# Down projection: its loads issued with a limit of 2048 on a row's piece

### What does this kernel compute?

```python
h = rmsnorm(x, pre_mix_g[l])
proj = jnp.einsum('bsd,de->bse', h, w_in[l])
...                                                    # two mixers, out projection, residual
h = rmsnorm(x, pre_ffn_g[l])
gu = jnp.einsum('bsd,df->bsf', h, w_ffn_in[l])         # 4096 -> 2 * 11008
g, up = jnp.split(gu, 2, axis=-1)
f = jnp.einsum('bsf,fd->bsd', jax.nn.silu(g) * up, w_ffn_out[l])   # 11008 -> 4096
x = x + rmsnorm(f, post_ffn_g[l])
```

### Which lines change?

The `dma_start` of gated quarters, of weight quarters and of tail weights gets `max_dma_last_dim=2048`: a row, which lies contiguous on both sides, is issued in pieces of about 2 KB in place of one run. What is loaded, from where, to where, by which engine and after which wait stays as it is. The loads of the tail activations, and all others of the kernel, are left alone.

```diff
@@ act_load (gated quarters, a row is 19 * 512 bfloat16)
-        e.dma_start(out=aop(g, RAW[g][q]).rearrange("p (k n) -> p k n", n=512), in_=ascr[h, :, k0:k0 + DM, :]).then_inc(
+        e.dma_start(out=aop(g, RAW[g][q]).rearrange("p (k n) -> p k n", n=512), in_=ascr[h, :, k0:k0 + DM, :],
+                    max_dma_last_dim=2048).then_inc(
             aq_in[q].sem, aq_in[q].step)
@@ b_load (weight quarters, a row is 19 * 256 float32, cast to bfloat16)
-        e.dma_start(out=BQ[q], in_=w_fo[P // 8, P % 8, int(q[0]) - 1, int(q[1]) - 1]).then_inc(
+        e.dma_start(out=BQ[q], in_=w_fo[P // 8, P % 8, int(q[0]) - 1, int(q[1]) - 1],
+                    max_dma_last_dim=2048).then_inc(
             bq_in[q].sem, bq_in[q].mark(P))
@@ wc_load (tail weights, a row is 10 * 512 float32, cast to bfloat16)
-            e.dma_start(out=wc_blk(c, 0, TL), in_=w_ft[c]).then_inc(wc_in[c].sem, wc_in[c].mark("wc"))
+            e.dma_start(out=wc_blk(c, 0, TL), in_=w_ft[c], max_dma_last_dim=2048).then_inc(wc_in[c].sem, wc_in[c].mark("wc"))
             return
-        e.dma_start(out=wc_blk(c, 0, 9), in_=w_ft[c][:, :9 * 512]).then_inc(wc_in[c].sem, wc_in[c].mark("wc0"))
-        e.dma_start(out=wc_blk(c, 9), in_=w_ft[c][:, 9 * 512:]).then_inc(wc_in[c].sem, wc_in[c].mark("wc"))
+        e.dma_start(out=wc_blk(c, 0, 9), in_=w_ft[c][:, :9 * 512], max_dma_last_dim=2048).then_inc(wc_in[c].sem, wc_in[c].mark("wc0"))
+        e.dma_start(out=wc_blk(c, 9), in_=w_ft[c][:, 9 * 512:], max_dma_last_dim=2048).then_inc(wc_in[c].sem, wc_in[c].mark("wc"))
```

### What did one profiled run look like?

How to read it: one execution, slowest core, us unless ns; L and a number is a source line. 1 busy time by engine, 2 the same in 40 slices (tenths; PEclk the granted TensorE clock), 3 DMA queues, 4 the chain that set the end, 5 groups by cost and what they waited for, 6 DMA issues and landing times.

```text
span 5160.0 us, 70640 instructions; the slowest of 8 cores (5135.8 to 5160.0 us)
## 1 busy us (share of the span) xinstructions
PE 4860.5 (94%) x27034; PEld 2639.5 (51%) x27328; DVE 2230.7 (43%) x2932; ACT 1220.6 (24%) x1889; POOL 941.0 (18%) x577
## 2 busy tenths in 40 slices
PE   4999999999899779999999999999998899999968
PEld 2444444444344334444444444444444788888844
DVE  4322166666221444443443443443443545554426
ACT  5553277777322330011011011011010000000003
POOL 0000000000000003334334334334332000000015
PEclk8999999999999889999999999999999999999989
DMA  7786433333755675555555555555555655867789
GB/s 208 151 172 149 83 67 58 58 56 57 178 115 112 185 225 101 98 102 95 98 102 94 99 102 94 99 103 93 99 103 129 130 123 116 207 151 157 159 213 308
DMA packets 178543, 651.30 MB, mean 126 GB/s; under 512 B 46498, under 2 KB 85410, under 8 KB 124834
## 3 DMA queue, kind: packets, MB, share of 16 engines
q0 software_dynamic: 49680, 372.27, 42.5%
q1 hardware_dynamic: 122052, 235.18, 14.1%
q10 hardware_dynamic: 6480, 39.32, 2.4%
HBM read 903.87 MB, written 115.08 MB: 197 GB/s over the span
## 4 chain that ended last, share of the span: by engine, by line
PE 85%; DMA 9%; DVE 2%; ACT 2%; issue 2%; another core or an unknown queue 1%; SPq 0%; ACTq 0%; DVEq 0%; POOL 0%; POOLq 0%
PE ps L432 17%; PE ps L1652 16%; PE ps L1904 15%; PE ps L1660 11%; PE ps L1644 11%; PE ps L1158 8%; PE ps L481 3%; DMA SB<-x_own 1%; PE ps L1926 1%; DMA hscr<-SB 1%; DMA SB<-w_fo 1%; DMA ascr<-SB 1%; DMA SB<-w_ft 1%; PE ps L426 1%
## 5 line engine op out<-in xcount | busy, mean ns | idle before, releaser
L432 PE MATMUL ps<-SB 128*128 128x512 bf16 x4608 | 1024.8, 383 | 6.4 <-ACT SB L1334 2.8
L1904 PE MATMUL ps<-SB 128*128 128x256 bf16 x8512 | 943.4, 275 | 47.1 <-DVE SB L2028 36.9
L1904 PEld LDWEIGHTS ps<-SB 128*128 128x128 bf16 x8512 | 836.8, 98 | 153.9 <-issue 50.4
L1652 PE MATMUL ps<-SB 128*128 128x512 bf16 x3854 | 872.1, 379 | 4.3
L1739 POOL TENSOR_TENSOR SB<-SB 128x2048 bf16<-128x2048 bf16 x164 | 674.8, 4131 | 977.0 <-PE ps L1652 977.0
L432 PEld LDWEIGHTS ps<-SB 128*128 128x128 bf16 x4608 | 449.6, 98 | 546.7 <-issue 25.9
L1652 PEld LDWEIGHTS ps<-SB 128*128 128x128 bf16 x3936 | 384.6, 98 | 464.9
L1660 PE MATMUL ps<-SB 128*128 128x512 bf16 x2624 | 593.2, 379 | 0.0
L1644 PE MATMUL ps<-SB 128*128 128x512 bf16 x2542 | 562.1, 379 | 4.3
L1158 PE MATMUL ps<-SB 128*128 128x512 bf16 x2005 | 447.1, 384 | 3.1 <-issue 0.9
L1660 PEld LDWEIGHTS ps<-SB 128*128 128x128 bf16 x2624 | 256.4, 98 | 309.9
(11 more groups left out here) (147 smaller groups left out, 3473.7 us busy)
## 6 DMA issues: line engine op xcount, KB each, us to landing
SB<-w_fi POOLq DMA_DIRECT2D x172, 1024.0 KB, 12.2
SB<-w_fo POOLq DMA_DIRECT2D x64, 1216.0 KB, 11.8
SB<-w_fm POOLq DMA_DIRECT2D x48, 1024.0 KB, 14.0
SB<-w_o POOLq DMA_DIRECT2D x32, 1024.0 KB, 8.6
out<-SB SPq DMA_DIRECT2D x56, 512.0 KB, 10.9
ascr<-SB SPq DMA_DIRECT2D x86, 256.0 KB, 3.6
SB<-ascr ACTq DMA_DIRECT2D x8, 2432.0 KB, 20.5
SB<-x_own SPq DMA_DIRECT2D x16, 1024.0 KB, 10.8
```

Source lines behind the costliest of these rows:

```text
L432: ins = e.matmul(ps4(bank), lhsT=u32(key)[:, kc, :], rhs=ht[:, 4 * half:4 * half + 4, kc, :], start=(kc == 0), stop=(kc == KC - 1))
L1652: ins = e.matmul(PS[bank][:, :], lhsT=w[:, k, :], rhs=hsum(n)[:, k, :], start=(k == 0), stop=(k == 15))
L1904: ins = e.matmul(PS[bank + t // 2][:, t % 2 * 256:(t % 2 + 1) * 256], lhsT=a[:, k * 512 + t * 128:k * 512 + (t + 1) * 128], rhs=b[:, k * 2 ...
```

### How long did it take before?

| | before |
|---|---|
| median of 3 runs | 5176.43 us (5163.66 to 5183.2) |
| profiled execution, its own time | 5161.58 us |
| its span, slowest core | 5160.0 us (cores 5135.8 to 5160.0) |
| mean granted TensorE clock | 0.971 to 0.975 of full speed |
| TensorE busy | 94% of the span |
| VectorE busy | 43% |
| GpSimd busy | 18% |
| down projection, first load to end | 3948.68 to 5160.0 us |
| DMA packets | 178543, 651.30 MB |
| GpSimd's DMA queue (q0) | 49680 packets, 372.27 MB, 42.5% of 16 engines |
| weight quarter, 1216 KB | 64 loads, median 11.8 us from issue to landing |
| gated quarter, 2432 KB | 8 loads, median 20.5 us |
| tail weights, 1280 KB | 7 loads, median 40.6 us |

### Faster or slower?

Change in run time: +1.4%.

The change made the kernel slower: 5247.56 us median (5233.23 to 5259.34, 4 runs) against 5176.43 us (3 runs), ratio 1.014 with a 95% interval of 1.010 to 1.018. In some executions, whatever the kernel, the cores of one die or of both are granted a lower clock for long stretches and take longer; they are left out of every comparison here. The profiled execution of the changed kernel took 5233.23 us, its slowest core 5231.7 us; the mean span of the 8 cores went from 5151.2 to 5208.1 us. The time lies outside the predicted range of 5150 to 5225 us.

The account below looks back on a forecast made before the run. The prediction took TensorE to bound the down projection, with a weight quarter's landing having about 1.5 us to spare. Its terms of 3, 2 and 5 us summed to plus 10 us, 5186 us, with a range of 5150 to 5225 us.

Parts of the forecast that it names:

- The path: Down projection: TensorE bounds it, and a weight quarter may land about 1.5 us later before the second product waits.
- The price of a piece: On the DMA engines: about 19 ns fixed for a piece, estimated from packets of 3.47 KB and 1.55 KB.
- the number of pieces: Weight quarter loads: rows of 19 KB become 4 to 10 pieces, adding 0.5 to 1.4 us a load.
- the 10 us of the sum: Whole kernel: 3 us steady blocks, 2 us first block and switch, 5 us tail weights, giving 5186 us.
- steady blocks: Down projection's steady blocks: the longer weight quarter loads just fit the spare time; 3 us counted.
- first block, and switch of the gated half: Where TensorE waits for sums behind loads, 36.9 us in all: 2 us added.
- tail weights: Before the tail: eight loads longer by 0.5 to 1.4 us each add 4 to 11 us; 5 taken.
- The strongest way to much slower: Landing grows by 3 us or more, 1.5 us wait in three products of 14 blocks: 5240 us; slower 0.27.
- The strongest way to faster: Short pieces share engines evenly, loads land together earlier, some 43 us saved: 5135 us; faster by over 0.5% 0.15.

### Why was the prediction wrong?

**What was right.** The path: TensorE bounds the down projection, and a weight quarter has little to spare ahead of the sum for the second product of a block: 1.5 us in the block that was read, 1.9 to 2.1 us in the mean of blocks and cores. The price of a piece: an estimate of 19 ns for each on an engine, worked out from two rows of another queue, and measured 14 to 19 ns, by cutting the weight quarters' rows into 8, 16 and 19 pieces (8.0, 9.5 and 9.8 us of the engines for a load, 7.2 us whole).

**The step that failed: the number of pieces.** The prediction took 4 to 10 pieces for a row of 19 KB, so 0.5 to 1.4 us more for a load, which just fits into 1.5 us. The row went as 16 pieces of 1216 B, because pieces are equal and 19 * 256 floats have no larger part that is not above 2048 B. A load costs the engines 2.3 us more (7.2 to 9.5 us), lands 14.6 instead of 11.8 us after its issue in the median, and no longer fits. With 8 pieces, inside the 4 to 10, the one comparable execution took 5180.46 us and the mean span grew by 10.6 us, about the 10 us of the sum.

**What failed with it: engine time is not lateness.** The sum set the engines' time for the pieces against the spare time. The quarter that TensorE waits for landed later by more than that: by 1.6 and 2.4 us with 8 pieces, which cost 0.8 us, and by 2.6 us (early blocks) and 4.7 us (last six blocks) with 16, which cost 2.3 us.

**The main cause of the outcome.** The weight quarters cut into 16 pieces land too late, and TensorE waits for their sums, in every one of the last six blocks and, of the second to eighth, in 34 of 56 (7 blocks on 8 cores). With the cut on the weight quarters alone the kernel took 1.0103 times as long (1.0064 to 1.0142), with TensorE's waits in the products at 88.7 us in the mean of 8 cores, the same as the 88.8 us of the whole change and against 44.8 us before; with all but the weight quarters cut it took 1.0007 times as long (0.9996 to 1.0019) with 43.7 us of waits. With rows whole and each load issued 2.8 us late the waits were 74.5 us and the ratio 1.0047 (1.0008 to 1.0085), so lateness without any cut brings two thirds of them. In the steady blocks the rest is a longer delay by the cut: over the kernel before, the changed one and five variants of them, the wait in a block follows the time at which the needed quarter lands, from 0.0 us at 12 us after its buffer was released to 3.9 us at 17.4 us, whether rows are cut or whole.

**The terms of the sum**, mean of 8 cores, by waits of TensorE before and after:

| term | forecast | measured |
|---|---|---|
| steady blocks (4080 to 4445, 4580 to 4960 us) | 3 us | 0.1 to 24.5 us |
| first block, and switch of the gated half | 2 us | 44.7 to 63.6 us, so 18.9 us |
| tail weights | 5 us | 41.2 to 37.5 us, so -3.7 us |
| slower matmuls in the products | none | busy 939.7 to 951.1 us, so 11.4 us |
| slower matmuls in the tail | none | busy 148.8 to 159.3 us, so 10.5 us |

All waits in the products grew by 44.0 us (the windows leave out what came after 4960 us); with 11.4, -3.7 and 10.5 us that is 62.2 us. TensorE ended the work ahead of the stage 2.0 us earlier and what follows its last matmul was 3.5 us shorter, which leaves the 56.9 us by which the cores' mean span grew. The steady blocks carry the largest error, since they go from fitting to not fitting. The term that the sum lacked altogether is the clock. In the products it mostly follows the gaps: with the weight quarters alone cut, whose profile has no stretch at 0.81, the matmuls were slower by 10.4 us too. In the steady blocks the granted clock was 1.00 before, and with the new gaps it was 0.98 on core 4 from 4600 to 4940 us, so that the products paid for the waits a second time. A gap of 1 to 4 us in a block was priced as a gap only.

In the tail it is another matter. There the clock fell to 0.81 for 46 to 67 us on every core while TensorE was busy without a gap. Neither the kernel with weight quarters alone cut (tail matmuls busy 145.8 us) nor the one with all but them cut (150.2 us) shows it, in one profile each, and what brought it about stays open. So these 10.5 us are not shown to be a price of the pieces, and the effect that is shown is nearer to the 1.0103 of the weight quarters alone than to 1.014.

**The tail.** Forecast was that dearer pieces delay it by 5 us. The loads of the tail share full engines, and cutting the tail weights gave other loads the way: the tail weights landed after 64.3 instead of 40.6 us, and the tail activations after 12.5 instead of 30.3 us. The bytes are the same, and the wait for tail weights stayed near 40 us (41.2 before, 37.5 us after). That it did not grow is no credit to the cut: with weight quarters alone cut, tail weights whole, it was 32.5 us.

**The rivals.** The strongest way to much slower was landings later by 3 us, a wait of 1.5 us in each of three products of 14 blocks, and 5240 us. Its condition nearly came about (2.8 us later in the median; for the needed quarter 2.6 us in the early blocks and 4.7 us in the last six) and its time is near the 5247.56 us, but that is in part luck: in the steady blocks only the second product of a block waits, and the steady blocks lost 24.4 us where this way had 63 us; the first block, the switch and the clock brought the rest. It had been left out of the range (its top was 5225 us), which rested on 10 pieces at most. The strongest way to faster, more even sharing of the engines (5135 us; 5176 less 43 is 5133), half exists: the sharing did change with the pieces, but with all but the weight quarters cut it moved waits from weights to gated quarters and saved nothing (1.0007).

### What carries over to other kernels?

Before a limit on a row's piece is priced, divide the row by it. Where the limit did not divide the row here (19456 B by 2048 B), the row went in more and smaller equal pieces (16 of 1216 B), and the count of packets in the profile tells at once what became of it. Price a load by engine time and piece (here 7.2 us plus 0.11 to 0.15 us for each further piece of a row). Then set its landing, not its engine time alone, against the spare time of the load that is needed first: the landing grew by one to three times what the engines' time grew. Where the spare time is crossed, each block waits, and the clock granted after the gaps takes a part again.

### What was not expected of the hardware?

- Cut rows give way to whole ones on other queues. In the kernels with weight quarters alone cut and with all but them cut, gated quarters landed after 15.1 and 31.8 us (20.5 us with all rows whole), and uncut tail activations after 26.2 us beside whole tail weights and 11.7 us beside cut ones. The Trainium skill, "DMA: Bandwidth & Descriptors", section "Queues, rings and completion order", says that a DMA engine takes turns between its queues packet by packet; the direction of these numbers agrees with that.
- GpSimd's own time to issue a load grows with the pieces: 0.53, 0.87, 1.14 and 1.34 us for 1, 8, 16 and 19 pieces of 128 rows. It is a small part of the loss: with rows whole and issue late by 0.77 us, the waits grew by 3.8 us, against 43.9 us with the rows cut.
- A higher DMA share was no sign of more work done: 0.69 at 155 GB/s before, 0.83 at 148 GB/s after, in steady blocks of the second half.
- The clock can fall with TensorE busy throughout: 0.81 for 15 us at a time on core 4 in the tail (5122 to 5137 us), in the one profiled execution of the whole change, so a slower stretch is not always the work of gaps.
